# Encoder block on eight cores: one sum of weights of each gate and up tile on GpSimd in place of VectorE

## The diff under test

The sum W11 + W22 for product 1 leaves VectorE's queue, in the pairs (`following`) and in `fresh_sums`. `w_first` makes it on GpSimd, as two instructions of 128 x 1024 a pair, and signals on a semaphore of its own, `w1_ok`. Product 1 waits for that in place of `ws_ok`. VectorE's in-place sum for product 5 waits for it too. In GpSimd's queue the two sums of pair jj stand ahead of the load of the tile four places behind the pair's gate tile, five places for the first Strassen pair. That is behind the second load that follows product 5 of the pair two before.

```diff
@@ pe_prog, strassen
-                    if m not in (4, 3):
+                    if m == 1:
+                        e.wait_ge(w1_ok, at(w1_ok, (s, j, g)))
+                    elif m not in (4, 3):
                         e.wait_ge(ws_ok, at(ws_ok, (s, j, m, g)))
@@ dve_prog, fresh_sums
-            for m in (6, 7, 1):
+            for m in (6, 7):
@@ dve_prog, strassen, following
-                if nj is not None:
+                if nj is not None and m != 1:
                     w_sum(s, nj, m, g)
@@ pool_prog
+        def w_first(s, j):
+
+            for g in range(2):
+                t = tile_of[s, "gu"[g], j]
+                wt = wview(t)
+                e.wait_ge(w_ld[t % NS], 16 * (t // NS + 1))
+                if j - 2 >= LEAD[s]:
+                    e.wait_ge(mm_ok, at(mm_ok, (s, "M", 1, j - 2, g)))
+                elif s == "f1":
+                    e.wait_ge(mm_ok, at(mm_ok, (s, "h", 0)))
+                else:
+                    e.wait_ge(h_sp[B][3], 32)
+                    e.wait_ge(mm_ok, at(mm_ok, (s, "up", B, 1)))
+                e.tensor_tensor(wsum[s][slot_of(s, j, 1, g)], wt[:, 0:8, 0:128], wt[:, 8:16, 128:256],
+                                ALU.add).then_inc(w1_ok, ev(w1_ok, (s, j, g)))
...
+            for s in ("f1", "f2"):
+                for jj in range(LEAD[s], NFC // 2):
+                    if tile_of[s, "g", jj] + (4 if jj > LEAD[s] else 5) == t:
+                        w_first(s, jj)
             if t >= NS:
                 done = marks.freed.get(("w", t - NS), (mm_ok, 1))
```

More of the change, by code:

```diff
@@ L381, in build_nc @@
     s4_ok = sem("s4_ok")
+    w1_ok = sem("w1_ok")
     st_ok = sem("st_ok")
```

## The computation

```
h = h + 0.5 * SwiGLU_1(RMSNorm(h))          D_FF = 5632
n = RMSNorm(h); z = n @ W_in                6 x 2048 columns
branch A: spatial gating in blocks of 128;  branch B: GLU, causal conv (31), LayerNorm, swish
m = sigmoid(gate_A) * proj_A(y_A) + sigmoid(gate_B) * proj_B(y_B)
h = h + m @ W_out
h = h + 0.5 * SwiGLU_2(RMSNorm(h))
h = h + sigmoid(RMSNorm(h) @ W_pg) * (p @ W_pp)
out = RMSNorm(h)
SwiGLU(x) = (silu(x @ W_gate) * (x @ W_up)) @ W_down
```

## Where the time went without the edit

| | |
|---|---|
| median of 3 runs | 3021.1 us (3018.7 to 3039.99) |
| the profiled execution | 3019.74 us |
| its span on the slowest core | 3018.2 us |
| the other cores' spans | 3013.6 to 3017.3 us |
| granted TensorE clock | 0.992 to 0.996 |
| TensorE, VectorE, ScalarE, GpSimd busy | 98%, 55%, 15%, 12% |

### One profiled run, no edit

How to read it: one execution, slowest core, us unless ns; L and a number is a source line. 1 busy time by engine, 2 the same in 40 slices (tenths; PEclk the granted TensorE clock), 3 DMA queues, 4 the chain that set the end, 5 groups by cost and what they waited for, 6 DMA issues and landing times.

```text
span 3018.2 us, 47930 instructions; the slowest of 8 cores (3013.6 to 3018.2 us)
## 1 busy us (share of the span) xinstructions
PE 2944.5 (98%) x18009; PEld 1401.5 (46%) x18009; DVE 1664.9 (55%) x2551; ACT 459.7 (15%) x781; POOL 362.2 (12%) x453
## 2 busy tenths in 40 slices
PE   5999999999999999999999999999999999999997
PEld 2544555455544544444444444444444444444445
DVE  2474256525646977742788752256632663265467
ACT  2110011100112121030012030121100110011233
POOL 0000000000022031110032110220000000000430
PEclk9999999999999999999999999999999999999999
DMA  8654864476477677888769889866558645855733
GB/s 193 129 95 92 212 144 85 84 200 142 81 213 163 119 135 145 149 148 152 139 117 164 151 165 195 187 140 128 92 117 222 127 84 120 203 111 122 147 61 112
DMA packets 81121, 421.29 MB, mean 140 GB/s; under 512 B 10368, under 2 KB 14720, under 8 KB 41856
## 3 DMA queue, kind: packets, MB, share of 16 engines
q0 software_dynamic: 40880, 291.26, 55.7%
q1 hardware_dynamic: 40016, 126.97, 12.2%
HBM read 650.72 MB, written 58.72 MB: 235 GB/s over the span
## 4 chain that ended last, share of the span: by engine, by line
PE 93%; DVE 3%; DMA 2%; issue 1%; ACT 0%; SPq 0%; POOL 0%; DVEq 0%; POOLq 0%; ACTq 0%
PE ps L507 54%; PE ps L577 30%; PE ps L700 7%; DMA low<-xT 1%; PE ps L669 1%; DMA ring<-f1g 1%; DVE low L1120 0%; DVE h L1120 0%; DVE h L1602 0%; PE ps L748 0%; DVE rs L1607 0%; PE ps L513 0%; DVE h L1362 0%; DVE rs L1115 0%; ACT sq L861 0%
## 5 line engine op out<-in xcount | busy, mean ns | idle before, releaser
L507 PE MATMUL ps<-low,ring 128*128 128x512 bf16 (+2 forms) x5440 | 1053.8, 354 | 5.8 <-DVE low L1293 5.7
L507 PEld LDWEIGHTS ps<-low,ring 128*128 128x128 bf16 x5440 | 481.3, 98 | 549.5 <-issue 17.5
L507 PE MATMUL ps<-h,ring 128*128 128x512 bf16 (+2 forms) x2432 | 509.6, 370 | 21.2 <-DVE h L1120 9.2
L507 PEld LDWEIGHTS ps<-h,ring 128*128 128x128 bf16 x2432 | 238.9, 98 | 284.8 <-issue 32.6
L1444 DVE SCALAR_TENSOR_TENSOR h<-low,dww_sb,h 128x512 f32<-128x512 bf16 x480 | 361.9, 819 | 0.0
L577 PE MATMUL ps<-low,ring 128*128 128x512 bf16 x1280 | 279.5, 379 | 0.9 <-DVE h L1362 0.9
L577 PE MATMUL ps<-h,ring 128*128 128x496 bf16 x1216 | 260.1, 372 | 0.0
L577 PEld LDWEIGHTS ps<-low,ring 128*128 128x128 bf16 x1280 | 125.2, 98 | 152.2 <-issue 1.4
L1362 DVE SCALAR_TENSOR_TENSOR low<-ps,low 128x496 f32<-128x496 f32 (+1 forms) x96 | 65.1, 679 | 218.3 <-PE ps L507 218.3
L1362 DVE SCALAR_TENSOR_TENSOR h<-ps,h 128x512 f32<-128x512 f32 (+1 forms) x96 | 65.6, 684 | 216.9 <-PE ps L507 216.6
L577 PEld LDWEIGHTS ps<-h,ring 128*128 128x128 bf16 x1216 | 117.7, 98 | 131.2
(11 more groups left out here) (172 smaller groups left out, 2653.9 us busy)
## 6 DMA issues: line engine op xcount, KB each, us to landing
ring<-win POOLq DMA_DIRECT2D x96, 1024.0 KB, 10.1
ring<-f1g POOLq DMA_DIRECT2D x22, 1024.0 KB, 10.8
ring<-f1u POOLq DMA_DIRECT2D x22, 1024.0 KB, 14.6
ring<-f2g POOLq DMA_DIRECT2D x22, 1024.0 KB, 10.4
ring<-f2u POOLq DMA_DIRECT2D x22, 1024.0 KB, 13.3
ring<-f1d POOLq DMA_DIRECT2D x16, 1024.0 KB, 12.0
hsp<-low SPq DMA_DIRECT2D x32, 512.0 KB, 11.9
h<-hsp SPq DMA_DIRECT2D x16, 1024.0 KB, 17.3
```

Source lines behind the costliest of these rows:

```text
L507: ins = e.matmul(out, lhs(k), rhs(k), start=(first and k == 0), stop=(k == nk - 1), skip_group_check=True)
```

## A guess before measuring

TensorE, busy 98% of the span, bounds the kernel, so a lighter VectorE returns at most 1.8 us. Hold-ups in the two stages' first pairs, 7.5 + 5.6 = +13 us on 3019.7, gave 3033 us, range 3017 to 3043.

## Measured

About level: a run takes 0.36% more time than it did.

The changed kernel takes 3032.6 us in the median of 17 runs (before: 3020.0 us of 17), a ratio of 1.0036, 95% interval 1.0024 to 1.0047, over the runs in which no die's clock was disturbed. The ratio makes the loss 10.9 us, with 7 to 14 us as its interval. The prediction was 3033 us. The size came out, but by another sum in two of its terms, as the traces show.

What follows compares the result with a forecast made beforehand.

Steps and rivals of the forecast that it cites:

- What bounds the kernel, and that a lighter VectorE can give back only 1.8 us: Feed-forward stages: TensorE busy 98%; of its two kinds of waits, only two waits for L1270, 1.8 us, can shrink.
- The price of 2.3 us: Each new 1024-column GpSimd sum: taken as twice the unhindered 512-column row, 2.3 us, between 1.15 and 2.8 us.
- The loads and GpSimd's queue cost nothing: GpSimd's queue: sums finish some 17 us ahead of the next weight load in steady pairs; cost nothing.
- The steady pair has cover: 37 of 39 pairs: VectorE is held, but 1.0 us is left before product 7's second half; cost nothing.
- First pair of stage 2, product 7 29.1 us behind product 4 (2100.5 - 2071.38): Stage 2's first Strassen pair: engines alternate, product 2 waits 3.1 us, product 7 starts at 2100.5 where it was 2093.06.
- The pair's cost of 7.5 us: Stage 2's first Strassen pair: product 7 later by 7.5 us, the 3.1 us wait ahead of product 2 included.
- First pair of stage 1, 5.6 us: Stage 1's first Strassen pair: VectorE held by GpSimd's sums, product 7 at 170.1 where it was 164.53, +5.6 us.
- 4.6 us of the third pair's sums fall among them: Stage 1's first pair: GpSimd's third-pair sums, 4.6 us, fall among VectorE's activation sums and the work after them.
- The sum of 13 us: Whole kernel: the two first pairs' losses, 7.5 + 5.6 us, make +13 us.
- A (no hold-up): Rival: bf16 sums don't hold one another, or GpSimd slips between; 1.8 us given back, 3018 to 3021 us; chance 0.20.
- B (steady pairs tip): Rival: GpSimd sums over 2.8 us without turns for VectorE delay product 7 in every pair, about 3078 us; chance 0.12.
- C (fast sums): Rival: GpSimd sums take 1.2 us, VectorE's spared time goes on waiting; +2 us, 3022 to 3024 us; chance 0.18.

Runs made afterwards that it cites:

- e4: Changed kernel with each GpSimd sum replaced by three zero fills of the same tile, product 1 left out of the result: 3017.5 us in the profiled execution.
- e1: Changed kernel with the first three Strassen pairs' sums of each stage back on VectorE, GpSimd keeping the 33 steady pairs: 3018.1 us, ratio 0.9999.
- e5: As e1, but GpSimd makes each sum twice in the 33 steady pairs: 3021.6 to 3022.6 us in five of six runs, ratio 1.0009.
- e6: Changed kernel plus 16 filler matmuls between products 6 and 7 of stage 2's first Strassen pair: 3029.9 us, ratio 1.0031.
- e8: Changed kernel with each GpSimd sum made as two instructions of 512 columns instead of one of 1024: 3030.9 us in the profiled execution.
- e3: Changed kernel with only the third Strassen pair's sums of each stage on GpSimd, the others on VectorE: 3030.3 us, ratio 1.0040.
- e2: Changed kernel with only the first two Strassen pairs' sums of each stage on GpSimd, the others on VectorE: 3020.7 us, ratio 1.0007.

## Review

### Why the prediction came out, point by point

- *What bounds the kernel, and that a lighter VectorE can give back only 1.8 us:* right in the main. The fills (e4) took VectorE's sums away without a hold, and gave 1.2 + 0.9 = 2.1 us. That the two feed-forward stages have only two kinds of such waits is wrong: the list also has 15.3 us for L1120 and L1148 ahead of stage 1's first Strassen pair, and 0.9 us for L1362 (L1366 after) in stage 2, which stayed. Neither is one that the moved sum could shorten.
- *The price of 2.3 us:* right, 2.335 and 2.305 us in the mean, holds included. Undisturbed, two take 4.21 us, 2.1 us each: less than twice the 1.154 us of the earlier trace rows.
- *The loads and GpSimd's queue cost nothing:* right (e1, e4).
- *The steady pair has cover:* right, ratio 0.9999 with only these pairs moved (e1). The cover is wider than was given: with every GpSimd sum made twice it cost some 2 us (e5), since the engines take turns: in a steady pair of e5 on core 0 the four in-place sums took 1.44, 2.01, 2.01 and 2.01 us.
- *First pair of stage 2, product 7 29.1 us behind product 4 (2100.5 - 2071.38):* 29.3 us on core 6, the new wait ahead of product 2 2.8 us for 3.1. The size is right and the way there isn't, so part of it is luck: 1.7 of the 29.3 us are products 2 and 5 at the lower clock, a term that the sum didn't have. And VectorE and GpSimd were to alternate from 2073.8 on, and instead one VectorE sum was held for 6.36 us, over the rest of one GpSimd sum, a load's issue and two more sums, and then all ran free. The earlier trace rows already had a hold over two sums in a row, which the prediction read as one instruction holding another.
- *The pair's cost of 7.5 us:* mis-sized, it is 10.4 us. The term that was missing is TensorE's clock: nothing was put down for what a wait does to the work behind it. Product 7 took 2.8 us longer, which fillers took away (e6). With the 1.7 us of products 2 and 5 the clock makes 4.5 of the 10.4 us.
- *First pair of stage 1, 5.6 us:* wrong on six cores of eight, 0.7 us, with product 7 22.8 us behind product 4 where 28.7 was forecast. The step that failed is "4.6 us of the third pair's sums fall among them": which engine got in first was taken as settled, and it differs from core to core though GpSimd starts at the same place (2.99 us behind the first activation sum on core 1 and on core 6). On cores 4 and 6 it went the other way, 5.2 and 6.2 us, of which the clock was 1.7 and 2.7 (product 7: 5.19 and 6.24 for 3.51); the rest, 3.5 us, is less than the 5.6 too.
- *The sum of 13 us:* it is made of a missing term of 2.8 us and one of 5.6 us that is 0.7 on most cores: 11.1 us a core. The chip's time is that of its slowest core, and in the profiled execution core 6 had the loss in stage 1 as well, 17.2 us in all. The runs behind the ratio fall in two groups, four at 3027.6 to 3028.3 us and ten, the profiled one among them, at 3030.7 to 3034.8, as they would if some had no such core and most had one. The cores' spans fit: in the four no core took over 3026.8 us, in the ten one to three cores took 3028.5 to 3033.3. Only the profiled run has a trace, so that these cores lost it in stage 1 is argued and not shown. Between the medians lie 12.6 us, by the ratio 10.9. The agreement with 13 us to the half microsecond is partly luck.
- *Rivals:* A (no hold-up) fell by L1208's 1.696 us, B (steady pairs tip) by e1 and e5, C (fast sums) by the 2.3 us.

Left open: what decides when VectorE gets its turn. A VectorE sum waited for one GpSimd sum in steady pairs, and for the rest of one and two more at the start of stage 2. Neither the length of GpSimd's instructions (e8) nor their number (e5) decides it alone. In the first pairs the moment seems to count: GpSimd's third pair of sums began 3.60 us (seven cores, stage 2) and 3.83 us (e3, all cores, stage 1) behind the start of the four activation sums of 1.15 us, in the fourth of them, and got in ahead of VectorE's next two sums; where it began 2.99 us (core 1, stage 1) or 3.17 us (core 7, stage 2) behind, in the third, VectorE ran on. On core 6 in stage 1 it was 2.99 us too and VectorE was held all the same, so this is a pattern and no rule. The clock may have a part in it: in the changed kernel and in e6, on all three cores where products 2 and 5 kept 7.07 us GpSimd began 3.17 us behind and VectorE ran on, and on all thirteen where they took 8.75 it began 3.60 us behind and VectorE was held. No run changed that clock by itself.

### What to carry to other kernels

An idle GpSimd isn't free help where its instruction reads SBUF beside VectorE instructions with two SBUF inputs (0.683 us became 1.696 in the mean): compare not the busy shares but the moments, and ask which instruction of the other engine is due while the moved one runs. Moving work costs where the queue that it is meant to relieve is in the chain that TensorE waits for: here in two of 39 pairs, and e1 shows that leaving out each stage's first three Strassen pairs makes the move neutral. And after the sum, ask what is waited for at all: six short waits for one operand, in plain sight in the list of waits, were worth 10 us, five times what sparing VectorE these sums gave at best (2.1 us in e4).

### What the runs showed of the hardware beside that

- A VectorE sum of 0.68 us was held for 6.36 us while GpSimd made its sums; with sums of half the size it was 6.90 us. GpSimd's fills of the same tile (0.951 us, no reading) held it not at all.
- TensorE's clock after a short wait: after 3.80 us of standing (core 6), 16 matmuls took 6.39 us for 3.61, so that the wait cost 6.6 us. After 2.77 to 2.79 us, 32 took 8.75 us for 7.07 on 19 cores of the 24 in the changed kernel, e2 and e6, and 7.07 us, no loss, on the five others. After 1.86 us (e8) there was no loss. After 4.65 us (e3, stage 2) 16 took 4.9 to 6.5 us, by the core.
- Eight cores that run one program drew different orders of turns within one execution (stage 1's first pair 27.2 to 32.7 us), so a loss that only two cores of eight had still set the time of the chip.
